# Prompt cross-attention: values times their rows of the output weight, formed per head, in place of context products

## What was changed

The memory values of the prompt are also kept turned (channels on partitions). For each head they are multiplied by that head's 512 rows of w_co, which gives 256 x 2048 products per head, kept on the chip as high and low parts. The turned probabilities of each head are split and stored, loaded again at the end, and multiplied with these products, tokens on partitions: the result is rows of tokens. The residual stream is turned and stored by tokens in the w_out stage. The sample tokens keep their contexts, which are multiplied with the whole fp32 rows of w_co as these pass by, four column groups at once. The context products of the prompt, the w_co product in its three forms, and the final turning are gone. The sample values are loaded by head and not by request. The diff, cut to its core:

```diff
-NTILE = 108
+NTILE = 116
...
-        x2T_d = nc.dram_tensor("x2T_scratch", [KT, P, TOK], F32, kind="Internal").ap()
-        kT_d = nc.dram_tensor("kT_scratch", [KT, P, MEM], F32, kind="Internal").ap()
+        x2_d = nc.dram_tensor("x2_scratch", [CH, P, D], F32, kind="Internal").ap()
+        x2s_d = nc.dram_tensor("x2s_scratch", [NS, KT, 4, NS], F32, kind="Internal").ap()
+        kvT_d = nc.dram_tensor("kvT_scratch", [2 * KT, P, MEM], F32, kind="Internal").ap()
+        pT_d = nc.dram_tensor("pT_scratch", [2, XH, 2, P, SEQ], F32, kind="Internal").ap()
...
+            if stage == "co":
+                return w_co[:, KW * j:KW * j + KW, q * 512:(q + 1) * 512]
...
+        def turn_natural(g, i):
+
+            def step(pe):
+                pe.wait_ge(pj_read, 4 * g + 4)
+                at_least(pe, kts_ready, 2 * g + i)
+                for d in range(2):
+                    for m in range(2):
+                        mm = pe.transpose(dk[:, 3, d * MEM + m * P:d * MEM + (m + 1) * P],
+                                          mst[:, m, (2 * i + d) * P:(2 * i + d + 1) * P], ident)
+                mm.then_inc(m_turned, 1)
+            return step
...
+        def turn_x2(i, bank):
+
+            def step(pe):
+                pe.wait_ge(pj_read, 80 + i + 1)
+                at_least(pe, x2_taken, i - 3)
+                for b in range(CH):
+                    mm = pe.transpose(dk[:, bank, b * P:(b + 1) * P], x2[bank % 2][:, b * P:(b + 1) * P], ident)
+                mm.then_inc(x2_turned, 1)
+            return step
...
+        def store_turned_probabilities(sp, h):
+
+            sp.wait_ge(pt_high.sem, pt_high.at(h + 1))
+            sp.wait_ge(pt_low.sem, pt_low.at(h + 1))
+            for i, x in enumerate((pt_hi[h], pt_lo[h])):
+                sp.dma_start(pT_d[i, h].rearrange("m p t -> p m t"), x[:].bitcast(F32)).then_inc(pt_stored[h].sem, 16)
...
         def sp_attention(sp):
             sp.wait_ge(part_done.sem, part_done.at(7 * GROUPS))
-            sp_vtb(sp, 0)
             for b in (2, 3):
                 load_keys(sp, b, 8, KT)
-            for b in (4, 5):
-                load_keys(sp, b, 0, 8)
-                load_keys(sp, b, 8, KT)
-            sp_vtb(sp, 1)
+            load_keys(sp, 4, 0, 8)
+            load_keys(sp, 4, 8, KT)
             sp.wait_ge(sc_done.sem, sc_done.at(1))
             sp_ktb(sp, 2)
-            for b, scored in ((6, 1), (7, 2)):
+            sp.wait_ge(sk_done.sem, sk_done.at(1))
+            load_keys(sp, 5, 0, 8)
+            load_keys(sp, 5, 8, KT)
+            load_values(sp, 0, 0, 4)
+            sp.wait_ge(sk_done.sem, sk_done.at(2))
+            load_product(sp, 0)
+            sp.wait_ge(sc_done.sem, sc_done.at(2))
+            sp_ktb(sp, 3)
+            load_turned_values(sp, 0)
+            for b, scored in ((6, 3), (7, 4)):
                 sp.wait_ge(sk_done.sem, sk_done.at(scored))
                 load_keys(sp, b, 0, 8)
                 load_keys(sp, b, 8, KT)
-            sp.wait_ge(sc_done.sem, sc_done.at(2))
-            sp_ktb(sp, 3)
-            sp.wait_ge(cx_done.sem, cx_done.at(4))
-            sp_vtb(sp, 2)
-            for b, scored in ((0, 3), (1, 4)):
-                sp.wait_ge(sk_done.sem, sk_done.at(scored))
-                load_values(sp, b)
-            sp.wait_ge(cx_done.sem, cx_done.at(8))
-            sp_vtb(sp, 3)
-            for b, scored in ((2, 5), (3, 6), (4, 7)):
-                sp.wait_ge(sk_done.sem, sk_done.at(scored))
-                load_values(sp, b)
+            load_values(sp, 0, 4, 8)
+            load_product(sp, 1)
+            store_turned_probabilities(sp, 0)
+            load_turned_values(sp, 1)
+            sp.wait_ge(sk_done.sem, sk_done.at(5))
+            load_product(sp, 2)
+            load_product(sp, 3)
+            store_turned_probabilities(sp, 1)
             sp.wait_ge(sk_done.sem, sk_done.at(NB))
-            sp.wait_ge(sc_done.sem, sc_done.at(XH))
-            load_values(sp, 5)
-            load_values(sp, 6)
-            sp.wait_ge(sv_done.sem, sv_done.at(3))
-            load_values(sp, 7)
-            sp.dma_start(raw[0][:], source("co", 0, 0)).then_inc(w_loaded[0], 16)
-            sp.dma_start(raw[1][:], source("co", 0, 1)).then_inc(w_loaded[1], 16)
-            sp.wait_ge(sv_done.sem, sv_done.at(NB))
-            sp.dma_start(raw[2][:], source("co", 0, 2)).then_inc(w_loaded[2], 16)
...
+        def pe_values(pe, h):
+
+            pe.wait_ge(pm_ready.sem, pm_ready.at(h + 1))
+            pe.wait_ge(values_loaded[h], 16 * NB)
+            if h == 0:
+                pe.wait_ge(rest_out.sem, rest_out.at(7 * PAIRS))
+            else:
+                pe.wait_ge(ctx_ready.sem, ctx_ready.at(h))
+            for r in range(2):
+                for m in range(2):
+                    for g in range(4):
+                        b = 2 * g + r
+                        mm = pe.matmul(pj[g * NS:(g + 1) * NS, 3, :], pmb[:, b, m, :], values[h][b // 4][:, b % 4, m, :],
+                                       start=(r == 0 and m == 0), stop=(r == 1 and m == 1))
+            mm.then_inc(sv_done.sem, 1)
...
             pe_prompt_scores(pe, 1)
-            turn(0)
+            pe_turn(pe, 0)
             scores(2)
-            context(0, every)
             scores(3)
-            turn(1)
-            scores(4)
-            context(1, every)
             pe_prompt_scores(pe, 2)
-            for b in (5, 6, 7):
+            pe_turn(pe, 1)
+            for b in (4, 5, 6, 7):
                 scores(b)
             pe_prompt_scores(pe, 3, turn_requests)
-            turn(2)
-            for b in (0, 1, 2):
-                values(b)
-            context(2, every)
-            turn(3)
-            for b in (3, 4, 5):
-                values(b)
-            context(3, every[0:2])
-            values(6)
-            values(7)
-            context(3, every[2:3])
-            pe.wait_ge(svr_a.sem, svr_a.at(1))
-            for d in range(DT):
-                mm = pe.transpose(pj[:, 1, d * P:(d + 1) * P], svr[:, d * P:(d + 1) * P], ident)
-            mm.then_inc(svr_turned.sem, 1)
-            context(3, every[3:4])
-
-        def by_head(x):
-
-            return x[:, :, SEQ:TOK].rearrange("p (h d) n -> p d h n", h=XH)
...
+            act_exps(act, 0)
+            act_turned(act, 0)
+            act_exps(act, 1)
+            act_turned_values(act, 0)
+            act_turned(act, 1)
+            act_exps(act, 2)
             sample_exps()
+            act.wait_ge(pt_stored[0].sem, pt_stored[0].at(32))
+            cast_high(act, "co", 0, 0)
+            act.wait_ge(prs_turned.sem, prs_turned.at(1))
+            act.activation(prt[:].rearrange("p m h n -> p (m h n)"), pj[:, 1, 0:MEM], ACT.Copy).then_inc(prt_ready.sem, 1)
+            act_turned_values(act, 1)
+            act_turned(act, 2)
+            act_exps(act, 3)
+            act_values(act, 0)
+            act_context(act, 0)
+            act.wait_ge(pt_stored[1].sem, pt_stored[1].at(32))
 
         def dve_attention(dve):
...
+        def sp_products(sp):
+            tiles = 4 * XH
+
+            def load_next(w):
+                if w + 3 < tiles and w > 0:
+                    load_product(sp, w + 3)
+            load_values_at = {2: (2, 0, 4), 3: (2, 4, 8), 4: (3, 0, 4), 5: (3, 4, 8)}
+            store_turned_probabilities(sp, 2)
+            store_turned_probabilities(sp, 3)
+            for w in range(tiles):
+                load_next(w)
+                if w == 2:
+                    for h in (2, 3):
+                        sp.wait_ge(pt_stored[h].sem, pt_stored[h].at(32))
+                if w in load_values_at:
+                    load_values(sp, *load_values_at[w])
+                if w in (4, 8):
+                    load_turned_values(sp, w // 4 + 1)
+                if w == 13:
+                    sp.dma_start(gain_rows[:], t["norm_final"].rearrange("(o n) -> o n", o=1).to_broadcast([P, D])).then_inc(gain_loaded.sem, 16)
+            sp.wait_ge(tile_done, TILE + 14)
+            load_probabilities(sp, 0, p_hi, 0, 2 * XH, p_hi_loaded)
+            sp.wait_ge(tile_done, TILE + 15)
+            load_rows(sp, 0)
+            load_probabilities(sp, 1, p_lo, 0, XH, p_lo_loaded[0])
+            sp.wait_ge(tile_done, TILE + 16)
+            load_probabilities(sp, 1, p_lo, XH, 2 * XH, p_lo_loaded[1])
+            sp.dma_start(s_rows[S_, :], x2s_d.rearrange("t k a i -> t (k a i)")).then_inc(xs_loaded.sem, 16)
+            load_rows(sp, 1)
+
...
+        def pe_products(pe):
+            def high_half(w, m):
+                h, c = divmod(w, 4)
+                n = 2 * w + m
+                if n == 0:
+                    pe.wait_ge(sk_done.sem, sk_done.at(NB))
+                    pe.wait_ge(exp_s.sem, exp_s.at(1))
+                if n == 1:
+                    pe.wait_ge(prt_ready.sem, prt_ready.at(1))
+                if n >= 3:
+                    pe.wait_ge(vw_high.sem, vw_high.at(n - 2))
```

(139 more changed lines are left out.)

882 lines of the change are left out of this document (335 added, 547 removed).

## What the kernel has to compute

```python
mk = (rmsnorm(mem, norm_mem) @ w_ck)          # (256, 4 heads, 512), prompt; the samples have theirs in a cache
mv = (rmsnorm(mem, norm_mem) @ w_cv)          # the same shape
...
x = x + concatenate([o_a, o_b]) @ w_out
h2 = rmsnorm(x, norm_cross)
qx = (h2 @ w_cq).reshape(bsz, t_len, X_HEADS, X_HEAD_DIM)
scores = einsum('bthd,bmhd->bhtm', qx, mem_k) * (X_HEAD_DIM ** -0.5)
probs = softmax(scores, axis=-1)
ctx = einsum('bhtm,bmhd->bthd', probs, mem_v).reshape(bsz, t_len, D_MODEL)
x = x + ctx @ w_co
y = rmsnorm(x, norm_final)
```

## Where the time went without the edit

| | |
|---|---|
| timed runs, median of 3 | 1629.12 us (1627.98 to 1635.42) |
| the profiled execution: its span | 1624.4 us |
| PE busy | 1602.5 us, 99% |
| DVE busy | 1028.8 us, 63% |
| ACT busy | 648.1 us, 40% |
| DMA | 263.35 MB, mean 162 GB/s |
| attention stage on PE | 1331.3 to about 1421 us |
| w_co stage on PE | 1424.05 to about 1620.5 us |

### Its profile

How to read it: one execution, slowest core, us unless ns; L and a number is a source line. 1 busy time by engine, 2 the same in 40 slices (tenths; PEclk the granted TensorE clock), 3 DMA queues, 4 the chain that set the end, 5 groups by cost and what they waited for, 6 DMA issues and landing times.

```text
span 1624.4 us, 31280 instructions
## 1 busy us (share of the span) xinstructions
PE 1602.5 (99%) x12618; PEld 1485.3 (91%) x12618; DVE 1028.8 (63%) x1734; ACT 648.1 (40%) x1099; POOL 187.1 (12%) x191
## 2 busy tenths in 40 slices
PE   7999999999999999999999999999999999999998
PEld 5887899999999999999999999999999996499998
DVE  5676547776867767667354563343798853399952
ACT  5666344343452444425422232222343423235442
POOL 0121000212121121211100001111000000001120
PEclk9999999999999999999999999999999999999999
DMA  7898644233342432424289956777523359953462
GB/s 272 250 310 252 217 110 113 74 95 92 81 119 53 108 98 67 111 53 131 78 192 232 244 146 177 213 227 217 160 78 97 99 217 419 394 154 106 129 190 111
DMA packets 321886, 263.35 MB, mean 162 GB/s; under 512 B 15241, under 2 KB 288530, under 8 KB 316450
## 3 DMA queue, kind: packets, MB, share of 16 engines
q1 hardware_dynamic: 299360, 245.21, 50.7%
q10 hardware_dynamic: 22434, 16.87, 3.8%
HBM read 218.09 MB, written 44.30 MB: 162 GB/s over the span
## 4 chain that ended last, share of the span: by engine, by line
PE 93%; DVE 3%; DMA 2%; ACT 1%; issue 1%; POOL 0%; SPq 0%; DVEq 0%; ACTq 0%
PE pj L288 52%; PE pj L487 11%; PE pj L2326 7%; PE dk L2326 5%; PE pj L3105 2%; PE dk L2592 2%; DMA w_raw<-in_w_co_dram 1%; PE dk L1915 1%; PE pj L2603 1%; PE pj L2625 1%; PE dk L1300 1%; PE dk L371 1%; PE dk L1316 1%; PE dk L3137 1%; PE dk L1416 1%
## 5 line engine op out<-in xcount | busy, mean ns | idle before, releaser
L288 PE MATMUL pj<-a_hi,w_high 128*128 128x272 f32 x1792 | 390.9, 299 | 3.0 <-DVE a_lo L2821 3.0
L288 PE MATMUL pj<-a_hi,w_low 128*128 128x272 f32 x1792 | 370.1, 288 | 0.0
L288 PE MATMUL pj<-a_lo,w_high 128*128 128x272 f32 x1792 | 369.6, 288 | 0.0
L288 PEld LDWEIGHTS pj<-a_hi,w_high 128*128 128x128 f32 x1792 | 279.6, 189 | 16.0 <-issue 7.8
L288 PEld LDWEIGHTS pj<-a_lo,w_high 128*128 128x128 f32 x1792 | 281.5, 188 | 0.0
L288 PEld LDWEIGHTS pj<-a_hi,w_low 128*128 128x128 f32 x1792 | 280.1, 189 | 0.0
L272 DVE TENSOR_TENSOR w_low<-w_raw,w_high 128x2048 fp32r<-128x2048 f32 x76 | 173.6, 2284 | 100.2 <-ACT w_high L262 100.2
L262 ACT ACTIVATE w_high<-w_raw 128x2048 fp32r<-128x2048 f32 x76 | 145.6, 1916 | 86.1 <-PE pj L288 47.2
L2210 ACT ACTIVATE q_high<-q_part 128x512 fp32r<-128x512 f32 x140 | 77.5, 620 | 74.6 <-DVE q_part L2264 35.4
L288 PE MATMUL pj<-mix_hi,w_high 128*128 128x272 f32 x512 | 105.9, 288 | 0.0
L288 PE MATMUL pj<-mix_lo,w_high 128*128 128x272 f32 x512 | 105.5, 288 | 0.0
(11 more groups left out here) (483 smaller groups left out, 2945.4 us busy)
## 6 DMA issues: line engine op xcount, KB each, us to landing
w_raw<-in_w_in_dram SPq DMA_DIRECT2D x48, 1024.0 KB, 6.0
w_raw_wide<-in_w_ck_dram SPq DMA_DIRECT2D x16, 1024.0 KB, 8.7
w_raw_wide<-in_w_cv_dram SPq DMA_DIRECT2D x16, 1024.0 KB, 6.3
w_raw<-in_w_out_dram SPq DMA_DIRECT2D x16, 1024.0 KB, 8.3
q_part<-in_w_cq_dram SPq DMA_DIRECT2D x48, 256.0 KB, 3.5
w_raw<-in_w_co_dram SPq DMA_DIRECT2D x8, 1024.0 KB, 8.1
q_part<-in_w_co_dram SPq DMA_DIRECT2D x32, 256.0 KB, 3.8
kin<-in_cache_mem_k_dram ACTq DMA_DIRECT2D x18, 256.0 KB, 6.2
```

Source lines behind the costliest of these rows:

```text
L288: mm = pe.matmul(pj[:, 2 * (q % 2) + b, 0:n], wt[:, k, :], x(k, o, n), start=(k == 0 and m == 0), stop=(k == KT - 1 and m == 2))
```

## Forecast, written ahead of the run

TensorE was taken to set the time, 293 us from 1331.3 to the end; 62 + 175 + 14 + 11 + 1 + 13 + 4 + 7 = 287 us, a gain of 6 from 1629.1, gave 1623 us, range 1605 to 1640.

## On the chip

Slower: a run takes 0.78% more time than it did.

The changed kernel takes 1642.51 us (median of 4 runs, 1639.87 to 1644.52) against 1629.64 us for the kernel before (median of 4): a ratio of 1.0078, 95% interval 1.0056 to 1.0099. It is slower by 0.8%, and the interval lies clear of 1. Four more runs of it, beside the experiments, had a median of 1641.64 us and a ratio of 1.0084 (1.0066 to 1.0101).

A forecast was written before the change was run, and what follows sets the result against it.

The forecast's parts named there:

- 13 us on these waits, 4 on the stage borders: Attention stage on: 13 us for waits on the last request's keys and the first stored probabilities, 4 us for stage borders.
- While the products run, 25 MB in 95 us should fit: Products of values and w_co: 25 MB of loads were expected to fit in 95 us while they run.
- way to the other side: Products: sample values queue ahead of w_co tiles, TensorE waits for weights and keys, 15 us more, 1638 us; slower: 0.20.
- The work of TensorE: From attention on: 62 us kept attention work, 175 for 768 matmuls, 14 for samples, 1 for turning sample contexts.
- ten matmuls of 512 columns: Products and token rows: ten take 2.28 us as in the memory stage, so 768 take 175 us.
- The samples' four-group matmuls: Samples times w_co: 64 fp32 matmuls in four column groups, a request's eight at 1.78 us, 14 us.
- The token rows: After the products: 384 matmuls of 512 columns for the token rows, 87.5 us predicted.
- The turns: Turning the residual and the values: 24 sets of four at 0.44 us, 11 us, inside stages that TensorE bounds.
- The tail: End of the kernel: add, square, root, scale and store, 7 us.

## Afterwards

### Why the prediction was wrong

The prediction was 1623 us, 6 us faster, with a range of 1605 to 1640; measured were 1642.5 us, 13 us slower. In terms of the profiled execution it expected an end at 1618.3 us (its sum of 287 us behind 1331.3, where the attention stage began before), and the end came at 1638.1, so 19.8 us are to be explained.

**The main cause of the slowdown: the loads of the attention and product stages no longer hide.** The DMA engines are full in the attention stage with or without the change (407 GB/s before, 404 after). The context products of the prompt, which the change removed, were 28 us of TensorE work that ran while those bytes came. Without them TensorE is idle for 31.2 us from the start of attention to the end, instead of 9.9. That, and 11.2 us of new turns ahead of the stage, outweigh the 18.9 us of busy time that the change saves. With three quarters of the sample values' loads left out (12.6 MB) and the same matmuls, the kernel took 1626.6 us instead of 1641.6, and TensorE's waits up to the token rows fell from 22.7 to 10.5 us. With ScalarE's and VectorE's waits put in another order it took 1639.1, and with the last keys loaded first as well 1641.3: the waits were still 22.6 and 20.3 us, and the products began at 1410.6 and 1410.3 us, against 1411.0 in the changed kernel, but at 1404.8 with fewer bytes.

**The step that failed: "13 us on these waits, 4 on the stage borders".** The prediction had seen the mechanism (the last request's keys land late behind the other loads, then ScalarE stands at the stored probabilities), and had mis-sized it. It had the keys wanted 36 us into the stage and landed after 44 us, behind 18 MB. Wanted after 36 us they were (49.5 us less 11.4 of waits and 2.5 of slow clock), but the last of them were used after 49.5 us, when 20.2 MB had been moved since the stage began. Measured are 22.7 us of idle time up to the token rows (16.0 in attention, 6.7 in the products). To these come 6.6 us in which TensorE ran at its lower clock after a wait, for which the sum had no term at all. I add these up from pairs in the trace: 32 score matmuls took 3.64 us instead of 1.93, the next 32 2.74 instead of 1.93, a run of 32 value matmuls 4.69 instead of 3.57, and four shorter ones 3.0 us more together. That makes 29.3 us where 17 were allowed: 12.3 of the 19.8.

**"While the products run, 25 MB in 95 us should fit" was wrong as well.** The mean fits: 32.4 MB were moved in 130.7 us, 248 GB/s. But the values of two heads are issued in four consecutive tiles. The turned values of the third head, issued behind them, took 12.4 us to land, and TensorE stood for 4.9 us, 6.7 in the products in all. The prediction's way to the other side, 15 us more, was that the sample values queue ahead of the w_co tiles here and TensorE waits for weights. They did queue ahead, but what they held back was the turned values, the other factor of the products, and not the w_co tiles.

**The work of TensorE was sized 5.8 us too low.** From the start of attention it was busy for 264.4 us; less the 6.6 of slow clock that is 257.8, where the prediction had 252. It took 2.28 us for ten matmuls of 512 columns from an unbroken stretch. In the products 24 of them took 5.70 us (2.04 + 0.91 + 1.83 + 0.92) instead of 5.47, as the eight right behind the samples' matmuls took 2.04 us and the other eight 1.83; that is 3.7 us over 16 tiles. The samples' four-group matmuls took 0.99 us in most tiles instead of 0.89, some 1.6 us. The token rows took 87.9 us, and 87.5 were predicted.

**The turns were right by their count:** 24 sets at 0.44 us, 11 us, were predicted, and the attention stage began 11.2 us later. With three of every four transposes left out the kernel took 1633.3 us instead of 1641.6, though the profiled executions differ by 4.9 us only. **The tail** took 8.4 us, and 7 were predicted. Together 12.3 + 5.8 + 1.4 + 0.2 are 19.7.

What was right besides: work was removed, 18.9 us of busy time net. It simply wasn't what set the end of the attention stage once it was gone.

Left open: the first head's probabilities could be stored ahead of the first values, which would release ScalarE's high cast sooner at the same number of bytes. This wasn't tried. In both other orders that store was still issued at 1388 us, and with the last keys first TensorE waited 6.2 us for a ScalarE that had stood 9.5 us at it; with few values it went out 13.5 us sooner. So how much of the wait belongs to the place of that store in the queue and how much to the bytes in all isn't settled. The orders that were tried gave 2.5 and 0.4 us by the medians, 4.3 and 2.1 us by the differences to the kernel before on the same chip.

### What to carry to other kernels

Before taking work off the busiest engine, see what runs beneath it: where the DMA share is at 1.0 behind a TensorE that is 100% busy, as in the attention stage before (1.03, 89.6 of 89.7 us), the stage has two limits at the same place, and it can shrink only by what its bytes allow. Divide the bytes that must land before the next stage by the rate that the trace shows, and take the larger of that and the work. A wait on VectorE or ScalarE has to be followed back to what that engine waited for; here a wait of 9.6 us on VectorE became, with VectorE out of the way, one of 9.0 us on a load. And a wait that removing work opens costs twice here: its length, and the slower clock behind it (22.7 and 6.6 us).

### What the runs showed of the hardware

A wait costs more than its length. After the idle 9.6 us the granted clock of TensorE was at half, the lower of its two levels (1.2 instead of 2.4 GHz), and the matmuls behind the wait ran at it. Stretches of the changed kernel, columns as above, the clock after the engines:

```profile
1373.50:1375.40 1.90, 1.90 (x33) 0.92 (x32) 0.00 (x0) 0.00 (x0) 0.00 (x0) 1.00 1.04 384
1380.00:1385.00 5.00, 0.00 (x0) 0.00 (x0) 1.94 (x3) 1.97 (x2) 0.00 (x0) 0.50 1.02 422
1385.00:1388.00 3.00, 2.96 (x29) 1.58 (x32) 2.92 (x4) 1.75 (x7) 0.00 (x0) 0.50 1.02 423
```

The matmuls concerned, from TensorE's timeline of the same run:

```profile
1373.48 1.93 PE L2657 MATMUL pj<-keys_raw_b,qmb 128*32 128x256 f32 x32
1385.04 3.64 PE L2657 MATMUL pj<-keys_w,qmb 128*32 128x256 f32 x32 [9.62 <-DVE qmb L2590]
```

A shorter wait did it too: with the last keys loaded first, 32 such matmuls took 3.24 us after 3.08 us of idle time, at a granted clock of 0.57 from 1381.9 to 1385.0 us. The Trainium skill ("TensorE: Matmul & The Clock Gate", section Part 1: The HAM clock gate) has the low clock as the state after idleness that activity releases; the trace agrees.

Issuing itself takes longer when the DMA engines are full. Four loads of sample values, 0.5 MB each, occupied SyncE for 9.99 us at 1353 us, where the DMA share was 1.02 (419 GB/s from 1352 to 1364 us). Four alike took 2.22 us at 1431 us, with the engines at a share of 0.26 just before (17 GB/s from 1429.0 to 1431.5). A w_co tile of 1 MB took 4.92 us to issue in the full queue, and one alike 0.37 us at 1440.9. What stands behind in SyncE's program goes out later by that much. SyncE's timeline of the changed kernel (start us, us, what):

```profile
1353.14 9.99 SPq L2499 DMA_DIRECT2D values<-in_cache_mem_v_dram  x4
1363.17 4.92 SPq L2539 DMA_DIRECT2D w_raw_wide<-in_w_co_dram  x1
...
1430.76 2.22 SPq L2499 DMA_DIRECT2D values<-in_cache_mem_v_dram  x4
1440.87 0.37 SPq L2539 DMA_DIRECT2D w_raw_wide<-in_w_co_dram  x1
```
